# Decay levels of gated linear attention: one tensor as both matmul operands instead of two

**Profile.** One profiled execution on the slowest core, in us unless ns is written; L12 is line 12 of the kernel. 1 busy time (PEld: TensorE's weight loads), 2 busy tenths in 40 slices (PEclk: granted clock), 3 DMA queues, 4 the chain that ended last, 5 costly groups with the idle time before them and its releaser, 6 DMA issues.

```text
span 785.1 us, 13438 instructions
## 1 busy us (share of the span) xinstructions
PE 766.8 (98%) x5570; PEld 714.0 (91%) x5570; DVE 468.8 (60%) x532; ACT 371.1 (47%) x440; POOL 56.3 (7%) x63
## 2 busy tenths in 40 slices
PE   7999899999999999999999999999999999999997
PEld 7889687799999999989989999999989999999996
DVE  4569756667676776776537635565774545454542
ACT  6534437455545445555455554545345343434331
POOL 1366400000000000011000000000000000000000
PEclk9999899999999999999999999999999999999999
DMA  7733331534555554444332444445454454555531
GB/s 301 304 121 117 108 109 54 212 111 162 169 206 172 202 193 182 162 160 157 134 140 108 165 158 161 161 167 203 169 168 154 164 207 164 188 186 190 186 108 53
DMA packets 18046, 128.30 MB, mean 163 GB/s; under 512 B 2000, under 2 KB 2256, under 8 KB 2768
## 3 DMA queue, kind: packets, MB, share of 16 engines
q1 hardware_dynamic: 18000, 127.63, 45.1%
HBM read 126.57 MB, written 1.05 MB: 163 GB/s over the span
## 4 chain that ended last, share of the span: by engine, by line
PE 90%; DVE 5%; ACT 2%; issue 1%; DMA 1%; POOL 1%; SPq 0%; DVEq 0%; ACTq 0%
PE ps L1370 28%; PE ps L1371 27%; PE ps L1372 27%; DVE low L903 2%; PE ps L1465 1%; PE ps L1359 1%; PE ps L1500 1%; DMA h<-in_x 1%; DVE h L933 1%; ACT xhi L569 1%; ACT hiw L539 1%; PE ps L1491 1%; PE ps L1474 0%; PE ps L1639 0%; PE ps L1501 0%
## 5 line engine op out<-in xcount | busy, mean ns | idle before, releaser
L903 DVE TENSOR_TENSOR low<-raw,hiw 128x2048 fp32r<-128x2048 f32 x117 | 273.2, 2337 | 184.8 <-ACT hiw L539 184.5
L1370 PE MATMUL ps<-xhi,hiw 128*128 128x256 f32 x1216 | 346.5, 285 | 4.3 <-DVE xlo L950 1.8
L1371 PE MATMUL ps<-xlo,hiw 128*128 128x256 f32 x1216 | 344.1, 283 | 0.0
L1372 PE MATMUL ps<-xhi,low 128*128 128x256 f32 x1216 | 344.0, 283 | 0.0
L539 ACT ACTIVATE hiw<-raw 128x2048 fp32r<-128x2048 f32 x117 | 223.2, 1911 | 90.9 <-PE ps L1372 90.9
L1370 PEld LDWEIGHTS ps<-xhi,hiw 128*128 128x128 f32 x1216 | 232.9, 192 | 8.2 <-issue 2.5
L1371 PEld LDWEIGHTS ps<-xlo,hiw 128*128 128x128 f32 x1216 | 233.0, 192 | 0.7
L1372 PEld LDWEIGHTS ps<-xhi,low 128*128 128x128 f32 x1216 | 233.0, 192 | 0.0
L1370 PE MATMUL ps<-hiw,yhi 128*128 128x512 f32 x208 | 81.5, 392 | 0.0
L1371 PE MATMUL ps<-low,yhi 128*128 128x512 f32 x208 | 81.2, 390 | 0.0
L1372 PE MATMUL ps<-hiw,ylo 128*128 128x512 f32 x208 | 80.9, 389 | 0.0
(11 more groups left out here) (191 smaller groups left out, 744.1 us busy)
## 6 DMA issues: line engine op xcount, KB each, us to landing
raw<-in_slabs SPq DMA_DIRECT2D x117, 1024.0 KB, 4.7
vec<-in_vec SPq DMA_DIRECT2D x1, 1258.5 KB, 8.6
cst<-in_cst SPq DMA_DIRECT2D x1, 1220.0 KB, 14.2
h<-in_x SPq DMA_DIRECT2D x2, 512.0 KB, 4.5
out<-h SPq DMA_DIRECT2D x2, 512.0 KB, 2.6
vec<-in_vec SPq DMA_DIRECT2D x1, 229.0 KB, 5.9
cst<-in_cst SPq DMA_DIRECT2D x1, 66.0 KB, 3.0
```

Source lines behind the costliest of these rows:

```text
L903: dve.tensor_tensor(low[:, n % SPLIT, :], raw[:, n % RAW, :], hiw[:, n % SPLIT, :].bitcast(F32), ALU.subtract).then_inc(lo_made, 1)
L1370: pe.matmul(o, whi, mhi, start=start, stop=False)
L1371: pe.matmul(o, whi, mlo, start=False, stop=False)
L1372: return pe.matmul(o, wlo, mhi, start=False, stop=stop)
```

**Old kernel.**

| what | us |
|---|---|
| median of 3 runs (lowest to highest) | 787.03 (786.16 to 788.04) |
| profiled execution, its own time | 786.88 |
| its span | 785.1 |
| TensorE busy | 766.8 (98%) |
| VectorE busy | 468.8 (60%) |
| GpSimd busy | 56.3 (7%) |
| L490, 8 instructions | 11.2 |
| L491, 8 instructions | 16.2 |
| L1005 at 48.79 us, with no GpSimd instruction beside it | 0.67 |
| TensorE busy in the stretch from 36 to 40 us, granted clock 1.00 | 2.54 |
| granted clock from 90 to 94 / 98 to 102 us | 0.78 / 0.86 |

**Reference program.**

```python
G = jnp.cumsum(to_chunks(log_a), axis=3)
diff = G_[:, :, :, None, :] - G_[:, :, None, :, :]
decay = jnp.exp(jnp.where(causal[None, None, :, :, None], diff, -jnp.inf))
A = jnp.einsum('bhtd,bhsd,bhtsd->bhts', q_, k_, decay)
```

**Change tried.** The tensor `Kl` goes. The first half of each block of `Dl` is multiplied by the keys and the second half by the queries, both in place. TensorE takes both operands from `Dl`. The entries of the product outside early keys and late queries come out otherwise than before, and the masks on VectorE drop them as before.

```diff
-        Kl = [piece(1024 + 512 * j, 2, T) for j in range(2)]
...
+        def level_halves(t, i):
+
+            L = GLA_LEVELS[1 + i]
+            v = t.rearrange("p a b -> p (a b)").rearrange("p (n l) -> p n l", n=2 * T // (2 * L))
+            return v[:, :, 0:L], v[:, :, L:2 * L]
...
                 pool.wait_ge(s("decay"), i + 1)
-                pool.tensor_tensor(Kl[i % 2], Dl[i % 2], gkT, ALU.mult)
-                pool.tensor_tensor(Dl[i % 2], Dl[i % 2], gqT, ALU.mult).then_inc(s("level_scaled"), 1)
+                early, late = level_halves(Dl[i % 2], i)
+                pool.tensor_tensor(early, early, level_halves(gkT, i)[0], ALU.mult)
+                pool.tensor_tensor(late, late, level_halves(gqT, i)[1], ALU.mult).then_inc(s("level_scaled"), 1)
...
-                    q_, k_ = Dl[i % 2], Kl[i % 2]
+                    q_ = k_ = Dl[i % 2]
```

More of the change, by code:

```diff
@@ L505, in _ @@
                     pool.wait_ge(*full(f"lev{GLA_LEVELS[i - 1]}_1"))
[L506 to L511, removed]
+                early, late = level_halves(Dl[i % 2], i)
+                g_early, g_late = level_halves(G, i)
+                mid = g_early[:, :, L - 1:L].broadcast_to([P, 2 * T // (2 * L), L])
+                pool.tensor_tensor(late, g_late, mid, ALU.subtract)
+                pool.tensor_tensor(early, mid, g_early, ALU.subtract).then_inc(s("level_diff"), 1)
                 if i:
```

**Estimate beforehand.** The prediction took TensorE to bound the kernel. It summed 1.9 us of shorter wait and 3.2 us of clock to 5.1 us, less about half a microsecond for later waits, giving 782.4 us, between 780.4 and 786.6 us.

**After the run.** Run time stayed within half a per cent, down by 0.27%.

The changed kernel takes 785.01 us (median of 19 runs, 781.94 to 785.65) against 786.95 us for the kernel before (19 runs beside it, 784.24 to 788.13). The ratio is 0.9973, with a 95% interval of 0.9965 to 0.9981. So the kernel became 0.27% faster, about 1.9 us of the 4.6 us that were forecast.

What follows compares the result with a forecast made beforehand.

Steps and rivals of the forecast that it cites:

- What bounds the stage: Whole kernel: TensorE, busy 98% of the span, bounds it; in this stage its 2.9 us wait for L1032 counts.
- the half microsecond that the forecast took off for later waits: After this stage: about half a microsecond of the 5.1 us gain would be lost to later waits of TensorE.
- VectorE and GpSimd shut each other out: Ahead of L1032: GpSimd lengthens the VectorE run by about 1.1 + 1.1 + 0.8 = 3.0 us.
- The run of VectorE ends 1.9 us earlier: Near 90 us: L1032 ends about 1.9 us earlier and TensorE's wait shrinks from 2.9 to about 1.0 us.
- the three lines that it took for stretched: VectorE run before L1032: L903 3.38 against 2.27 us, L1005 1.80 against 0.67 us, L1031 1.10 us.
- The clock gives 3.2 us: Behind the long wait: TensorE's half clock to about 98.5 us costs about 3.2 us and goes with the wait.
- its rule: TensorE's clock: 1.46 us idle from 36 to 40 us left it at 1.00, so the fall goes with the long wait.

**Why the forecast had the right sign, and more than twice the size.**

The main cause of the measured outcome is GpSimd's shorter work beside VectorE. Before, two multiplications of 128x512 in each decay level kept VectorE waiting, and VectorE in turn kept TensorE waiting for 2.9 us near 90 us. With the multiplications halved that wait is 1.6 us. When one whole multiplication was put back on GpSimd, with everything else as changed, the wait was 3.5 us and the kernel took 787.48 us against 786.78 us for the kernel before. The kernel gained about 1.2 us from the shorter wait and 0.7 us from TensorE's clock, by the mean clocks and spans of 41 executions before and 19 after, which were not timed side by side. The clock's share is good to about 0.6 us.

**What bounds the stage: right.** The forecast said that TensorE bounds the kernel, that GpSimd's own time doesn't count, and that one wait of TensorE for a run of VectorE does. The lead of the changed kernel was 1.85 us at its softmax step at 124.59 us and 1.9 us at the end, so nothing was lost on the way, and the half microsecond that the forecast took off for later waits was not needed. In the other direction, 2.05 us of useless products put on TensorE at 106 us, where it had no wait, raised the time from 786.55 to 787.65 us, by a ratio of 1.0029. One detail was named wrongly: the level multiplied ahead of the run is level 4, not level 2. No number rests on that.

**VectorE and GpSimd shut each other out: right.** In the trace of after, L908 takes 2.94 us from 89.98 us, of which the first part lies beside a half multiplication that ends at 90.77 us; alone it takes 2.27 us. The instruction that reads one operand from PSUM (L1012 after, L1007 before) takes 0.69 us before, after, and with the work put back, beside a GpSimd instruction too. The Trainium skill, page "SBUF — State Buffer", section "Who interferes with whom", says that a VectorE instruction with two SBUF inputs contends with a GpSimd instruction that reads SBUF, and that the order of issue decides which of the two is blocked. The traces agree on both points: L903, issued during a GpSimd multiplication, took 3.38 us, and the multiplication issued during that L903 took 3.31 us, against 1.27 to 1.30 us with nothing in its way.

**The run of VectorE ends 1.9 us earlier: mis-sized, it was 1.30 us.** The forecast took 0.61 us for a half multiplication, from a subtraction of that shape; a half multiplication takes 0.74 us where nothing is in its way. Counted from the start of this run of VectorE, GpSimd's work ended after 5.44 us where it had been 9.21 us, so 3.8 us earlier and not the 4.4 us forecast. The forecast also counted only the three lines that it took for stretched. The blocks on two of them fell from 1.1 us each to 0.7 us, against the 0.6 us forecast, and the one on L1031 went away. But L1010, an addition of two tensors in SBUF (a multiplication of that shape takes 0.69 us alone), went from 0.94 to 1.32 us, as the shorter GpSimd instructions now end at other times. The halved work saves 0.43 + 0.44 + 0.81 us and gives 0.38 us back.

**The clock gives 3.2 us: this is the step that failed.** The forecast took the fall of one execution (0.50 from 94 to 98 us) as what every execution pays before, and took it as gone after. Neither holds. (The half clock lasted to about 99.1 us and not, as the forecast has it, to 98.5 us; its 3.2 us already count that.) First, the fall costs the kernel before 2.6 us on average: with useless products of zeros put into this wait, so that TensorE isn't idle there, and nothing else changed, it took 784.63 us (ratio 0.9967, 0.9953 to 0.9981). This term was too large by 0.6 us, which is within the interval. Second, and this weighs more, the clock can still fall behind a wait of 1.6 us. In one profile of the changed kernel it stayed at 1.00 behind that wait. In another, with more products of zeros at the start of the kernel, it was 0.57 from 90 to 94 us behind the same 1.6 us. Filling the changed kernel's wait with such products brought it to 783.00 us (ratio 0.9951), so the clock still cost it 0.22%, or 1.7 us, where the forecast had nothing; by the mean clocks it was 1.0 us. The clock's part of the change is then 2.6 - 1.7 = 0.9 us by the ratios of these runs, and 2.7 - 1.0 = 1.7 us by their mean clocks. It is 0.7 us by the mean clocks of 41 executions before and 19 after. No run tells these values apart, but all are well below 3.2 us.

The forecast had one piece of evidence for its rule, a wait of 1.46 us near 39 us behind which the clock stayed at 1.00. That was one case, from one execution. It recurs, 1.5 us long, in the profiles of all the runs, and the clock was 1.00 there each time; so it held where it was taken from, but not for the 1.6 us near 90 us. What sets the two waits apart isn't shown. The Trainium skill, page "TensorE: Matmul & The Clock Gate", section "What's actually happening", says that the watch over TensorE's activity runs freely and isn't set by the start of a kernel, so that the same kernel shifts clock at different points from run to run. The executions here agree in that the clock differs from run to run: the spans of the unchanged kernel reach from 782.5 to 786.6 us, with mean clocks from 0.998 to 0.993.

**Why the two profiles mislead.** Set side by side, they show a gain of 4.2 us in the stage of the change, 1.3 us of wait and the rest clock, which looks like the forecast. The loss of 2.35 us at the start looks like bad luck. The fall at the start does come and go in both kernels. But with 6 more products of zeros there, which shorten that wait in both kernels, the changed kernel stood 1.7 us below the unchanged one by the medians and 2.4 us by the ratios. Had the start hidden the gain, it would have been 3 to 4.5 us. So the pair of profiles overstates what the stage gains on average. How the falls at the start and near 93 us hang together in one execution stays open, since only the profiled executions show where the clock fell.

**The sum.** The forecast was 1.9 + 3.2 - 0.5 = 4.6 us. Measured are 1.2 to 1.3 us of wait, 0.7 us of clock (0.9 to 1.7 us in the runs with products of zeros) and nothing to take off, against 1.94 us between the medians.

**What to carry to other kernels.**

Where VectorE feeds TensorE, GpSimd's instructions on SBUF are not free even if GpSimd is nearly idle, so look for VectorE instructions that take longer than the same shape does elsewhere, and shorten what GpSimd runs beside them. Count also that shorter instructions fall on new neighbours. Price a fall of TensorE's clock by its mean over many executions, and do not book it as saved unless the wait in front of it is filled or gone; if the wait must stay, products of zeros in it were worth about as much here (2.2 to 2.6 us in the kernel before) as the change itself.

**What the runs showed of the hardware.**

- A wait of 2.9 us of TensorE ended with a fallen clock in all four profiles that had it (0.50 for at least 1 us behind it), and so did one of 3.5 us. One of 1.6 us did so in one of two profiles, and two of 0.9 and 0.2 us in none. The wait of 1.5 us near 40 us left it at 1.00 in all nine profiles. At the start of the kernel, waits of 2.6, 3.0, 3.1 and 3.2 us were followed by a clock near half, and waits of 1.9 us and less were not.
- The length of the fall differs for the same wait. In three profiles of 2.9 us the clock missing from 90 to 102 us adds up to 3.4 us, 3.4 us and 1.7 us.
- A multiplication of 128x256 on GpSimd takes 0.74 us and a subtraction of the same shape 0.61 us, the first alike in pieces of 4 to 128 neighbouring elements. Behind a VectorE instruction that reads two tensors in SBUF it takes up to 2.9 us.
